# Dilated attention in a four-layer forward pass: the query root is applied to the scores instead of to the queries

### What is the reference?

```
q = q * rsqrt(mean(q*q) + 1e-6) * g_q        # one root for each row and head
k = k * rsqrt(mean(k*k) + 1e-6) * g_k
s = q . k * 64**-0.5 + bias[bucket(distance)]  # -inf outside the window
p = softmax(s);  o = p . v
```

### What does the change do?

The query is no longer scaled. Its raw copy goes straight into `qh`, in two buffers by the parity of p, and `score` waits for that copy. The gain of q and the factor 64**-0.5 are folded into the gain of k. The squares of q are summed in four column parts of 128 rows each, 32 partitions apart, with 16 columns of ones for each head; the roots are made on 128x128 instead of 128x512; one transpose turns them, so that the root of a row stands in that row's partition; ScalarE copies the 8 columns that are needed (four row tiles by two heads) out. `centre` multiplies the scores by that column and adds the bias, with one operation for each row tile: two of 256 columns in group 0, four of 128 in groups 1 and 2. On TensorE the transpose stands behind projection unit 0 of k (at p = 22 ahead of it); on ScalarE the root of q stands ahead of the two `exps`, and the copy-out between them.

```diff
-        rq, rk = self.rs[:], self.tmp[:, 4, :]
+        rq, rk = self.rs[:, 2 * P:2 * P + 16].rearrange("p (s c) -> p s c", s=2), self.tmp[:, 4, :]
+        q_root = self.rs[:, 0:P]
 ...  square_sums, TensorE
-                nc.tensor.matmul(self.ps[:, "qk".index(kind), :], blk, sq, start=True, stop=True).then_inc(sg[f"ss_{kind}"], 1)
+                for t in range(TT):
+                    last = nc.tensor.matmul(self.ps[32 * t:32 * t + 32, 0, 0:P], blk[:, 48:80], sq[:, t * P:(t + 1) * P],
+                                            start=True, stop=True)
+                last.then_inc(sg["ss_q"], 1)
+
+            def turn_roots(p):
+                pe.wait_ge(sg["q_root"], sg.at("q_root", p + 1))
+                nc.tensor.transpose(self.ps[:, 0, P:2 * P], q_root, ident).then_inc(sg["q_root_T"], 1)
 ...  score
-                pe.wait_ge(sg["ready_q"], sg.at("ready_q", 8 * g + j + 1))
+                pe.wait_ge(sg["raw_q"], sg.at("raw_q", 8 * g + j + 1))
 ...  TensorE, iteration p
+                if p == 22:
+                    turn_roots(p + 1)
                 project("k", p + 2, 0)
+                if p < 22:
+                    turn_roots(p + 1)
 ...  ScalarE, new
+            def roots_out(p):
+                act.wait_ge(sg["q_root_T"], sg.at("q_root_T", p + 1))
+                if p >= 2:
+                    act.wait_ge(sg["added"], sg.at("added", 2 * su(*divmod(p - 1, 8), 0)))
+                nc.scalar.activation(rq[:, p % 2, :], self.ps[:, 0, P:2 * P:16], ACT.Copy).then_inc(sg["root_q"], 1)
 ...  ScalarE, iteration p
+                root("q", p + 1)
                 exps(g, j, 0, 0)
+                roots_out(p + 1)
                 exps(g, j, 0, 1)
-                if p < 22:
-                    root("q", p + 1)
 ...  centre, VectorE
-                nc.vector.tensor_tensor(s_sb[:, hh, :], self.ps[:, 4 + hh, :], bias[:, b, :], ALU.add).then_inc(sg["added"], 1)
+                v.wait_ge(sg["root_q"], sg.at("root_q", 8 * g + j + 1))
+                for y in range(per[g]):
+                    c, own = slice(y * K, (y + 1) * K), 2 * (u * per[g] + y) + hh
+                    last = nc.vector.scalar_tensor_tensor(s_sb[:, hh, c], self.ps[:, 4 + hh, c], rq[:, j % 2, own:own + 1],
+                                                          bias[:, b, c], ALU.mult, ALU.add)
+                last.then_inc(sg["added"], 1)
 ...  VectorE
-            nc.vector.tensor_scalar(g_qk[:, :, 0], g_qk[:, :, 0], HD ** -0.5, None, ALU.mult)
+            nc.vector.scalar_tensor_tensor(g_qk[:, :, 1], g_qk[:, :, 0], HD ** -0.5, g_qk[:, :, 1], ALU.mult, ALU.mult)
 ...  VectorE, iteration p
                 turned(g, j, 0, 0)
-                scale("q", p + 1)
```

More of the change, by code:

```diff
@@ L1896, in dilated @@
         qh, kh = self.work(11264, (2, SEQ)), self.work(12288, (2, SEQ))
-        qs, ks, sq = (self.work(19456 + 512 * n, (SEQ,)) for n in range(3))
+        ks, sq = (self.work(19968 + 512 * n, (SEQ,)) for n in range(2))
         bias = self.work(15360, (4, SEQ))
@@ L2298, in _ @@
             values(rows_of(0, 6, 1))
+            turn_roots(0)
             self.ada_sums(pe, 6, 36, 37, 1, False)
@@ L2376, in root @@
                     return
-                x = rq if kind == "q" else rk
                 act.wait_ge(sg[f"ss_{kind}"], sg.at(f"ss_{kind}", p + 1))
-                if p > 0:
-                    act.wait_ge(sg[f"ready_{kind}"], sg.at(f"ready_{kind}", p))
-                nc.scalar.activation(x, self.ps[:, "qk".index(kind), :], ACT.Ln, scale=1.0 / HD, bias=self.eps[:, 0:1])
-                act.drain()
-                nc.scalar.activation(x, x, ACT.Exp, scale=-0.5).then_inc(sg[f"root_{kind}"], 1)
+                if kind == "q":
+                    x, sums, done = q_root, self.ps[:, 0, 0:P], sg["q_root"]
+                else:
+                    if p > 0:
+                        act.wait_ge(sg["ready_k"], sg.at("ready_k", p))
+                    x, sums, done = rk, self.ps[:, 1, :], sg["root_k"]
+                nc.scalar.activation(x, sums, ACT.Ln, scale=1.0 / HD, bias=self.eps[:, 0:1])
+                act.drain()
+                nc.scalar.activation(x, x, ACT.Exp, scale=-0.5).then_inc(done, 1)
+            def roots_out(p):
+                if p >= 24:
+                    return
+                act.wait_ge(sg["q_root_T"], sg.at("q_root_T", p + 1))
+                if p >= 2:
+                    act.wait_ge(sg["added"], sg.at("added", 2 * su(*divmod(p - 1, 8), 0)))
+                nc.scalar.activation(rq[:, p % 2, :], self.ps[:, 0, P:2 * P:16], ACT.Copy).then_inc(sg["root_q"], 1)
             def exps(g, j, u, hh):
@@ L2425, in _ @@
             root("q", 0)
+            round_to(12)
+            roots_out(0)
             round_to(first_unit[0] + 2)
@@ L2497, in raw, with scale_key @@
                     v.wait_ge(sg[f"sq_{kind}"], sg.at(f"sq_{kind}", p))
-                nc.vector.tensor_copy(qs if kind == "q" else ks, self.ps[:, "qk".index(kind), :]).then_inc(sg[f"raw_{kind}"], 1)
-            def scale(kind, p):
+                nc.vector.tensor_copy(qh[:, p % 2, :] if kind == "q" else ks, self.ps[:, "qk".index(kind), :]).then_inc(sg[f"raw_{kind}"], 1)
+            def scale_key(p):
                 if p >= 24:
@@ L2625, in _ @@
             v.wait_ge(sg["dil_g"], sg.at("dil_g", 16 * 12))
-            nc.vector.tensor_scalar(g_qk[:, :, 0], g_qk[:, :, 0], HD ** -0.5, None, ALU.mult)
+            nc.vector.scalar_tensor_tensor(g_qk[:, :, 1], g_qk[:, :, 0], HD ** -0.5, g_qk[:, :, 1], ALU.mult, ALU.mult)
             v.drain()
-            scale("k", 0)
-            scale("q", 0)
+            scale_key(0)
             value_rows(0, 1)
             raw("k", 1)
-            scale("k", 1)
+            scale_key(1)
             raw("q", 1)
@@ L2681, in _ @@
                     centre(g, j, 1, 1)
-                    scale("k", p + 2)
+                    scale_key(p + 2)
                     turned(g, j, 1, 0)
```

16 lines of the change are left out of this document (10 added, 6 removed).

### What does the profiler show before the change?

One profiled execution on the slowest core, in us unless ns is written; L12 is line 12 of the kernel. 1 busy time (PEld: TensorE's weight loads), 2 busy tenths in 40 slices (PEclk: granted clock), 3 DMA queues, 4 the chain that ended last, 5 costly groups with the idle time before them and its releaser, 6 DMA issues.

```text
span 3315.8 us, 61867 instructions
## 1 busy us (share of the span) xinstructions
PE 3167.5 (96%) x24916; PEld 2433.6 (73%) x24916; DVE 1905.6 (57%) x2433; ACT 1252.6 (38%) x2222; POOL 1284.4 (39%) x734
## 2 busy tenths in 40 slices
PE   6999899999999989999999998888899999999999
PEld 3466688887767767788887876666688888488887
DVE  6377465564464555656555785555567555753444
ACT  4455321224555555531223533333322224242223
POOL 0145244445546544344444332100255444044444
PEclk9999999999999999999999999899999999999999
DMA  8142254443434333245443221000165443023332
GB/s 310 52 124 87 67 190 150 171 172 107 109 85 125 107 93 96 79 162 171 159 164 115 77 71 44 10 13 20 41 202 190 133 161 105 17 89 95 100 96 89
DMA packets 284539, 368.68 MB, mean 111 GB/s; under 512 B 63352, under 2 KB 212380, under 8 KB 274076
## 3 DMA queue, kind: packets, MB, share of 16 engines
q1 hardware_dynamic: 280060, 354.72, 33.9%
q10 hardware_dynamic: 4256, 10.81, 0.8%
HBM read 352.87 MB, written 12.58 MB: 110 GB/s over the span
## 4 chain that ended last, share of the span: by engine, by line
PE 66%; issue 13%; DVE 8%; POOL 6%; DVEq 3%; ACT 2%; DMA 1%; ACTq 1%; SPq 0%; POOLq 0%
PE ps L585 10%; PE ps L586 10%; PE ps L589 10%; POOL w_lo L573 5%; PE ps L2160 2%; PE ps L2162 2%; PE ps L2161 2%; PE ps L1410 2%; PE ps L1316 1%; PE ps L2190 1%; PE ps L2192 1%; PE ps L2191 1%; PE ps L2200 1%; PE ps L1422 1%; PE ps L3164 1%
## 5 line engine op out<-in xcount | busy, mean ns | idle before, releaser
L573 POOL TENSOR_TENSOR w_lo<-w_raw,w_hi 128x1024 fp32r<-128x1024 f32 x288 | 714.0, 2479 | 984.3 <-ACT w_hi L564 984.3
L585 PE MATMUL ps<-h_hi,w_hi 128*128 128x512 f32 x2304 | 899.7, 390 | 9.9 <-DVE h_lo L995 3.7
L586 PE MATMUL ps<-h_hi,w_lo 128*128 128x512 f32 x2304 | 898.1, 390 | 0.0
L589 PE MATMUL ps<-h_lo,w_hi 128*128 128x512 f32 x2304 | 821.8, 390 | 0.0
L564 ACT ACTIVATE w_hi<-w_raw 128x1024 fp32r<-128x1024 f32 x288 | 305.5, 1061 | 1061.1 <-PE ps L589 1038.6
L585 PEld LDWEIGHTS ps<-h_hi,w_hi 128*128 128x128 f32 x2304 | 433.4, 188 | 104.8 <-issue 6.5
L589 PEld LDWEIGHTS ps<-h_lo,w_hi 128*128 128x128 f32 x2304 | 433.4, 188 | 90.5
L586 PEld LDWEIGHTS ps<-h_hi,w_lo 128*128 128x128 f32 x2304 | 433.4, 188 | 89.3
L2084 POOL TENSOR_TENSOR w_lo<-w_raw,w_hi 128x512 fp32r<-128x512 f32 x208 | 270.3, 1312 | 320.6 <-ACT w_hi L2353 317.2
L995 DVE TENSOR_TENSOR h_lo<-big,h_hi 128x512 fp32r<-128x512 f32 x100 | 242.7, 2427 | 228.3 <-ACT h_hi L564 228.2
L748 DVE SCALAR_TENSOR_TENSOR big<-yT,cond,big 128x2048 f32<-128x2048 f32 x63 | 176.6, 2804 | 86.9 <-DMA yT<-in_ada_w 86.5
(11 more groups left out here) (561 smaller groups left out, 5312.9 us busy)
## 6 DMA issues: line engine op xcount, KB each, us to landing
w_raw<-in_mlp_w SPq DMA_DIRECT2D x128, 512.0 KB, 3.6
yT<-in_ada_w SPq DMA_DIRECT2D x56, 1024.0 KB, 5.8
w_raw<-in_dil_w_in SPq DMA_DIRECT2D x192, 256.0 KB, 3.1
w_raw<-in_ffn_w_up SPq DMA_DIRECT2D x176, 256.0 KB, 3.0
w_raw<-in_ffn_w_down SPq DMA_DIRECT2D x44, 512.0 KB, 3.6
h_free<-in_ada_w SPq DMA_DIRECT2D x18, 1024.0 KB, 5.0
w_raw<-in_ab_w_in SPq DMA_DIRECT2D x70, 256.0 KB, 2.9
yT<-in_ada_w SPq DMA_DIRECT2D x32, 512.0 KB, 6.0
```

The lines of the kernel that those rows point to most:

```text
L573: self.nc.gpsimd.tensor_tensor(self.w_lo[:, s, :], self.w_raw[:, s, :], self.w_hi[:, s, :].bitcast(F32), ALU.subtract).then_inc(sg["w_spli ...
L585: self.nc.tensor.matmul(out, w_hi, h_hi, start=start, stop=False)
L586: self.nc.tensor.matmul(out, w_lo, h_hi, start=False, stop=False)
L589: return self.nc.tensor.matmul(out, self.w_hi[:, s, lo:lo + P], self.h_lo[:, h, :], start=False, stop=stop)
```

### How long did it take before?

| | us |
|---|---|
| median of 3 runs (lowest, highest) | 3317.45 (3314.88, 3321.31) |
| the profiled execution's own time | 3317.82 |
| its span, from the first to the last instruction | 3315.8 |
| TensorE busy | 3167.5 (96%) |
| VectorE busy | 1905.6 (57%) |
| ScalarE busy | 1252.6 (38%) |
| GpSimd busy | 1284.4 (39%) |

### What did the forecast say?

TensorE's own work sets the pace, except where it waits for the exponentials' chain in groups 1 and 2. Terms -3.0 + 5.3 + 0.3 + 1.0 + 2.5 = +6.1, clock +3.2, total +9.3: median 3326.8 us, range 3313 to 3338.

### Did it help?

The edit hardly moved the run time (+0.35%).

| | before | after |
|---|---|---|
| median of 12 runs each, side by side (lowest, highest) | 3317.22 (3311.91, 3322.82) | 3326.40 (3323.81, 3338.87) |
| the profiled execution's own time | 3317.82 | 3326.74 |
| its span | 3315.8 | 3324.7 |
| TensorE, VectorE busy | 3167.5, 1905.6 | 3160.0, 1912.7 |

The ratio is 1.0035, with a 95% interval of 1.0025 to 1.0045: the change makes the kernel slower by 0.35%. TensorE is busy for 7.5 us less, VectorE for 7.1 us more, and the time grows by 9.2 us.

The account below looks back on a forecast made before the run.

Parts of the forecast that it names:

- chain plus clock falls: Likeliest case: the longer VectorE chain costs +6.1 us, one to three more clock falls +3.2; chance 0.47.
- rival A: The chain grows as said but the clock doesn't fall more: +6.1 us, 3323.5; chance 0.25.
- TensorE's saving: q's sum of squares in column parts, transpose added: 0.60 us saved, 24 times, counting only where the turn has slack.
- rival C: TensorE's column parts save nothing because their edges drain: group 0's 3.6 us goes, 3330; chance 0.10.
- VectorE's pieces: Cutting centre into row tiles costs +0.48 us each in groups 1 and 2, +0.20 in group 0.
- rival B: VectorE's pieces cost only their elements, +0.06 us in groups 1 and 2, nothing in group 0: 3315; chance 0.10.
- rival D: VectorE's pieces don't overlap, +0.94 us a centre: +9 more and clock falls, 3338; chance 0.08.
- Group 0: Pairs 0 to 7: six with slack gain 3.6 us, pair 4 loses 0.2, pair 6 loses 0.4; together -3.0.
- Ordinary pairs: Eleven pairs of groups 1 and 2 whose turn lacks slack: 0.48 us longer each, +5.3 together.
- Pair 22: Its transpose waits about 1 us for its root, within the turn's wait; ScalarE's moved roots cost nothing.
- Pair 14: TensorE waits for `rows_lo`, which stands behind both `centre`: +0.96 us.
- `HAND` pairs: Pairs 9, 13, 17, where TensorE waits for copy L2589 behind both `centre`: +0.96 us twice, +0.55 once, +2.5 together.

Follow-up runs that it names:

- experiment 1: The changed kernel with each centre as one 512-column operation using the first row tile's root column: 3317.87 us, ratio 1.0005 to the kernel before.
- experiment 2: The kernel before with only centre's add cut into pieces of 256 or 128 columns: 3326.74 us, ratio 1.0027 to the kernel before.
- experiment 9: The changed kernel with one more unused 256-column product ahead of the four parts of q's sum: 3341.03 us, ratio 1.0065 to the kernel before.
- experiment 11: The changed kernel with row maxima in PSUM and, in pairs 8 to 21, head 0's turn inside projection unit 1 of k: 3312.89 us, ratio 0.9986.
- experiment 7: The change in group 0 only, groups 1 and 2 as in the kernel before: 3318.42 us, ratio 1.0005 to the kernel before.
- experiment 5: The changed kernel with the raw row maxima of groups 1 and 2 in PSUM instead of SBUF: 3325.11 us, ratio 1.0024 to the kernel before.
- experiment 6: The kernel before with the raw row maxima of groups 1 and 2 in PSUM instead of SBUF: 3314.21 us, ratio 0.9992 to the kernel before.
- experiment 12: As experiment 11, with ScalarE in pair 22 doing rows_out first, then the root and its copy-out: 3313.87 us, ratio 0.9989 to the kernel before.
- experiment 3: The changed kernel with the root's copy-out ahead of rows_out and the exponentials in pair 22: 3333.27 us, ratio 1.0047 to the kernel before.

### Why was the prediction right, and where its steps were not?

The forecast was 3326.8 and the likeliest case (chain plus clock falls); the median is 3326.4. The mechanism, a saving on TensorE that falls into a wait and a longer chain on VectorE that counts in full, is shown by experiments 1, 2, 9 and 11. The close number is luck in two ways. The stage itself lost 11.7 where 9.3 was forecast, and the rest of the span, 2.8 shorter in the profiled execution, closes the gap. And within the stage errors of opposite sign cancel: the ordinary pairs' sum is near the forecast because pair 22 lost 2.2 us by a cause that was put at nothing, while four pairs lost nothing. The time alone would not tell the forecast from rival A; the windows of pairs 9 and 17 do.

- **TensorE's saving** was to be 0.60 a pair, and is 0.40 (pairs 1 to 3: 24.95 to 24.55): the four parts occupy 0.47, not 0.225, and the transpose 0.09. The L816 row gave the rate inside a row of 16 products, where the edges are shared; with two edges for four products they would be half of it; no run takes the edges apart from the rest. The Trainium skill's rule (TensorEngine Tiling (Array Packing), Key Properties) that a change of mode drains the engine fits this: 0.25 us over the rate. I took it for a rival and let the rate win. In rival C the edges cost the whole saving; the pairs of group 0 rule that out, in the kernel after and in experiment 7.
- **VectorE's pieces**: +0.48 a `centre` forecast, +0.44 measured (1.13 against 0.69); group 0 +0.20 and +0.19. That rules out rival B (+0.06) and rival D (+0.94). The estimate from the Trainium skill ("VectorE: DVE Perf Modes", the TRN2 errata) was +0.37.
- **Group 0**: -3.0 forecast, -2.0 measured; five of the six pairs gave 0.40 to 0.42 and pair 5 0.47, not 0.60. That pairs 4 and 6 would lose (+0.2, +0.4) was right: +0.28, +0.25.
- **Ordinary pairs**: +5.3 forecast, +5.7 measured, with another composition. Only 16, 18 and 20 behave as the step says. 10 and 12 lose nothing, since the small minimum was already waiting for GpSimd; 8 and 15 lose nothing either, and would not without that hold (5 and 6); 11 loses 1.25 since its minimum now waits longer; 21 loses 0.12; 22 loses 2.22. The step failed by reading pair 18 as every pair: L2526 in pair 10 stood in the trace at 1.24 us. The Trainium skill has the rule (SBUF — State Buffer, "SBUF: two separate sides"): of an operation of VectorE with two inputs in SBUF and one of GpSimd that reads SBUF, the one that starts first keeps a shared pair of ports for its whole instruction, and the other is blocked. Experiments 5 and 6 agree: with one input in PSUM, 165 ns in all 32 cases.
- **Pair 22**: that ScalarE's root moves to where it is idle, for nothing, was wrong. In the kernel before, pair 22 has the rows ahead of the root; the change turns that around. ScalarE was idle, but its next work was the rows that VectorE's `centre` stands behind; a wait for the sum and 0.65 us of root ahead of them moved the whole chain by 1.3 us. The transpose's wait for its root was to lie within the wait of the turn; in the trace the turn doesn't wait in pair 22, and TensorE stands three times ahead of it, for the copy-out, the rows and the root (before: 0.5 us for the rows and 0.2 for the exponentials):

```profile
PE ps L2139 <- ACT rs L2412: 1.4, 1, 1.4
PE ps L2139 <- DVE h_lo L2610: 1.0, 1, 1.0
PE ps L2213 <- ACT rs L2404: 0.9, 1, 0.9
```

  Experiment 12 shows the part of ScalarE's order, 1.3 of the 2.2 us.
- **Pair 14**: +0.96 forecast, +0.28. Both `centre` were longer as said: the turn comes 10.89 after the score instead of 10.49. Why the rest of the pair gave 0.1 back is open; it takes 36.9 to 38.7 us over the kernels, with 3.4 to 10.2 us of it at 1.2 GHz.
- **`HAND` pairs**: +2.5 and the clock's +3.2, together 5.7; measured +5.9. Two falls were forecast, and two that cost time came, at pairs 9 and 17, each behind a wait for the statistics; 1.6 us each. That it was these two is partly luck: the same waits had no fall behind them in experiment 3 (pair 9) and 5 (pair 17), and the third fall, in pair 14, fell into a wait. Pair 9's further 1.7 is the pieces and the held minimum (375 to 1216 ns). Pair 13 lost only 0.15; pairs 10, 12 and 15, named as candidates, had no fall.
- **The start of the stage**: 0 forecast, +1.42 measured: the clock stands at 1.2 GHz for 10.2 us at 787 instead of 3.4. The kernels of this study start in 58.6 to 62.3 us, those with the change too, so this is no steady part of it.
- **What would show it**: waits for the exponentials of 18 us were forecast, 13.9 came. A clean pair's wait grows by 0.50 + 0.23 = 0.73, not 1.08: the turn comes 0.50 later (5.06 to 5.56), and TensorE is there 0.23 earlier, since the sum saves 0.49 and the transpose, last ahead of the turn, takes 0.26 of it back.

### What carries over to other kernels?

Where an engine stands at a wait, its saving is worth nothing and every operation of the chain that it waits for counts in full; move the wait behind more work first (experiment 11), then the same saving pays. Read the step for each iteration, not for one that is clean: a constant end time under changed lengths (here the turn at 6.1 us after the score in pairs 10 and 12, before and after) means that something else ends the chain. Before work is put where an engine is idle, look at who waits for its next instruction.

### What did the runs show of the hardware?

- A VectorE operation on four columns, all in SBUF, took from 0.17 to 1.28 us, the long ones ending with GpSimd's operation beside them; with one operand in PSUM it took 165 ns every time.
- Four independent operations of 128 columns take 1.13 us (343 ns each by their rows), two of 256 columns 0.88 (477 each), one of 512 0.746.
- A product of 256 columns and full height put ahead of the column parts cost 0.64 us in group 0, more than half of the old sum's 0.96 for 512 columns (0.48).
- Ahead of the two added falls of the clock that cost time TensorE had stood for 2.80 us (pair 9) and 1.88 us (pair 17) for the statistics. In experiment 3 the same wait of pair 9, 2.78 us, had no fall behind it, and pair 13 had one; in experiment 5 the same wait of pair 17, 1.89 us, had none. A wait of that length is followed by a fall sometimes, not always:

```profile
PE ps L2281 <- DVE big L2625: 2.8, 1, 2.8
```

is the row of experiment 3, TensorE's waits from 1065 to 1082, with pair 9 at 25.85 us.
